# Neighbourhood attention with its position bias added in PSUM by an identity matmul instead of multiplied in after the exp

## Chip, cores and metric

One Trainium2 chip. The batch of 8 is split over its 8 cores, one sample each; all cores run the same program and exchange nothing. The metric is the device time of the slowest core, in microseconds (us).

## Reference

```python
def neighbourhood_attention(q, k, v, rpb):      # q, k, v: (B, T=64*64, H=8, dh=64)
    # each token at (row, col) attends to the clamped 8 x 16 window of the 64 x 64 grid
    s = einsum('bhjqd,bhijkd->bhjqik', q_row, k_band) * dh ** -0.5
    s = s + bias                                # rpb looked up by row and column distance
    s = where(col_ok, s, -inf)
    p = softmax(s over the window's keys)
    return einsum('bhjqik,bhijkd->bhjqd', p, v_band)

def reference(...):
    h = rmsnorm(x, norm_mix_g)
    proj = h @ w_in                             # 1024 -> 512 (u) + 3 * 512 (q, k, v)
    a = pool_mixer(u, w_pool, pool_scale)       # windows 2, 4, 8, 16, then 4 linear maps
    b = neighbourhood_attention(q, k, v, rpb)
    x = x + concat([a, b]) @ w_out
    h = rmsnorm(x, norm_mlp_g)
    x = x + square(relu(h @ w_up)) @ w_down
    return rmsnorm(x, final_g)
```

## The kernel before, in words

A core has 4096 tokens, 32 tiles of 128 tokens (two grid rows each). The kernel has two phases with all tiles in each. Phase A makes x plus the mixers' output and stores it; phase B is the MLP and the final norm. Every engine runs its instructions in the order in which the Python program emits them; waits between engines are derived from buffers (`Buf`).

Phase A runs nine steps s = 0 to 8 (`step`, L489). Step s < 8 projects the four tiles 4s to 4s+3: sixteen groups of eight matmuls of 512 columns (L341, L357), four each for u, k, v and q. Each group's PSUM bank (two banks, `big`, in turn) is evacuated by `copy_evac`, which is told to use DVE. Step s >= 1 finishes the tiles of step s-1. GpSimd makes the pooled means (`fin_pool`, L433, a chain of 19 operations), as soon as u is there. The attention of a tile is two units, one for each four heads (Q). A unit has four or five chunks of 128 keys (`pair_chunks`), taken in pairs; one pair is a "fill" (L378): four score matmuls of 64 rows and 128 columns for each chunk (L391), in two PSUM tiles S, one for even and one for odd heads, each with two copies; then two exps on ScalarE (L398) with the scale 0.125, into Pb; then one multiplication on DVE for each chunk (L403) with the table Ttab, the exp of the position bias (exp(-200) = 0 where a key is outside of the window). `attn_pv` (L409) multiplies probabilities with v and a column of ones (L417), and DVE divides (L420, L421). It is emitted one unit late, behind the second fill of the next unit. `attn_finish` transposes the result (L429) and `fin_wout` (L466) runs the output projection of the tile.

The projection groups of step s after u are "fillers": one is emitted behind each of the first eight fills, later one behind every second, and the output projections follow in the same list. After unit 2 come the four pooling matmuls (`fin_poolmm`, L458), after unit 3 the norms of the next four tiles on ScalarE (`prep_norm`, L318: square with a sum, Ln, Exp), and the step ends with the transposes of those tiles (`prep_T`, L324). In step 0 there is nothing to finish: the sixteen groups run, then norms and transposes for step 1.

The table is built before step 1 (`late_setup`, L482): w_out is loaded on GpSimd's queue, and nine pieces of the bias on SP's queue through two slots of xr (L486), each turned into a part of Ttab by an exp on ScalarE (L487).

Phase B (L590 on) has up and down projections with their own loads; it starts after a barrier.

Of the kernel before, what the change touches and what calls it, by code (L numbers as in the profile page):

```python
# [7 lines left out]
BF16 = mybir.dt.bfloat16  # L8
AF = mybir.ActivationFunctionType
ALU = mybir.AluOpType  # L10
# [157 lines left out]
def build_nc(stage="full"):  # L168
    nc = bass.Bass("TRN2", target_bir_lowering=False)

    def din(name, shape):
        return nc.dram_tensor(name, shape, F32, kind="ExternalInput").ap()
# [9 lines left out]
    btab = din("btab", [9, 128, 1024])  # L182
# [4 lines left out]
    out = nc.dram_tensor("out", [T, D], F32, kind="ExternalOutput").ap()  # L187
    x1s = nc.dram_tensor("x1s", [T, D], F32).ap()

    with ExitStack() as st:  # L190
        P = Prog(nc, st)
        big = [nc.alloc_psum_tensor("big%d" % i, [128, 512], F32) for i in range(2)]
        Tb = nc.alloc_psum_tensor("Tb", [128, 1024], BF16)
        Sb = [[nc.alloc_psum_tensor("S%d%d" % (par, s_), [128, 2, 2, 128], F32) for s_ in range(2)] for par in range(2)]
# [3 lines left out]
        b_Sb = [[Buf(), Buf()], [Buf(), Buf()]]  # L198
# [5 lines left out]
        A = Alloc(nc, "a_")  # L204
# [6 lines left out]
        ident = A("ident", [128, 128], BF16)  # L211
# [3 lines left out]
        gmix_sb = A("gmix", [128, 8], F32)  # L215
        invc_sb = A("invc", [128, 2, 4, 8], F32)
        eps_sb = A("eps", [128, 1], F32)
        Ttab = A("Ttab", [128, 9, 1024], BF16)
        qT = A("qT", [128, 2, 4, 512], BF16)
        kT = A("kT", [128, 3, 4, 512], BF16)  # L220
        Va = A("Va", [128, 3, 4, 8, 65], BF16)
        U = A("U", [128, 2, 4, 528], F32)
        xr = A("xr", [128, NXR, D], F32)
# [3 lines left out]
        Pb = A("Pb", [128, 2, 6, 4, 128], BF16)  # L227
# [10 lines left out]
        b_ident, b_wpool, b_ps, b_gmix, b_invc, b_eps = Buf(), Buf(), Buf(), Buf(), Buf(), Buf()  # L238
        b_win = [Buf() for _ in range(4)]
        b_wout = [Buf() for _ in range(8)]  # L240
        b_Ttab = [Buf() for _ in range(9)]
        b_stage = [Buf(), Buf()]
        b_q = [[Buf() for _ in range(4)] for _ in range(2)]
        b_k = [[Buf() for _ in range(4)] for _ in range(3)]
        b_v = [[Buf() for _ in range(4)] for _ in range(3)]
        b_U = [[Buf() for _ in range(4)] for _ in range(2)]
        b_hT = [Buf() for _ in range(4)]
        b_xa = [Buf() for _ in range(NXA)]
        b_xr = [Buf() for _ in range(NXR)]
# [3 lines left out]
        b_Pb = [[[Buf(), Buf()] for _ in range(6)] for _ in range(2)]  # L253
# [16 lines left out]
        for blk in (0, 2, 3, 1):  # L270
            P.dma("pool", lambda e, blk=blk: e.dma_start(out=w_in_sb[:, :, blk * 512:(blk + 1) * 512],
                                                         in_=w_in[:, blk * 512:(blk + 1) * 512].rearrange("(c p) n -> p c n", p=128)),
                  "win%d" % blk, writes=[b_win[blk]])
            for kc in range(8):
                P.op("dve", lambda e, blk=blk, kc=kc: e.tensor_scalar(out=w_in_sb[:, kc, blk * 512:(blk + 1) * 512], in0=w_in_sb[:, kc, blk * 512:(blk + 1) * 512],
                                                                      scalar1=gmix_sb[:, kc:kc + 1], scalar2=None, op0=ALU.mult),
                     reads=[b_gmix], writes=[b_win[blk]])
# [5 lines left out]
        def next_big():  # L283
            i = state["nb"] % 2
            state["nb"] += 1
            return big[i], b_big[i]

        def copy_evac(out_ap, in_ap, reads, writes, eng=None):
            if eng is None:
                eng = "act" if state["ev"] % 2 == 0 else "dve"  # L290
                state["ev"] += 1
            if eng == "act":
                return P.op("act", lambda e: e.copy(out=out_ap, in_=in_ap), reads=reads, writes=writes)
            return P.op("dve", lambda e: e.tensor_copy(out=out_ap, in_=in_ap), reads=reads, writes=writes)  # L294

        def rms_h(xt_ap, b_x, hslot, col):
# [37 lines left out]
        def proj_groups(s):  # L334
            sq, sk, su = s % 2, s % 3, s % 2

            def fm_group(oc):
                def run():
                    bank, bb = next_big()
                    for kc in range(8):  # L340
                        P.op("pe", lambda e, kc=kc, bank=bank: e.matmul(bank[:], lhsT=w_in_sb[:, kc, oc * 128:(oc + 1) * 128], rhs=hT[:, kc, :],  # L341
                                                                        start=(kc == 0), stop=(kc == 7)),
                             reads=[b_win[oc // 4]] + b_hT, writes=[bb], signal=(kc == 7))
                    j = oc % 4
                    if oc < 4:
                        copy_evac(U[:, su, j, 8:520], bank[:], [bb], [b_U[su][j]], eng="dve")
                    elif oc < 8:
                        copy_evac(qT[:, sq, j, :], bank[:], [bb], [b_q[sq][j]], eng="dve")
                    else:
                        copy_evac(kT[:, sk, j, :], bank[:], [bb], [b_k[sk][j]], eng="dve")  # L350
                return run

            def v_group(i):
                def run():
                    bank, bb = next_big()
                    for kc in range(8):
                        P.op("pe", lambda e, kc=kc, bank=bank: e.matmul(bank[:], lhsT=hT[:, kc, i * 128:(i + 1) * 128], rhs=w_in_sb[:, kc, 1536:2048],  # L357
                                                                        start=(kc == 0), stop=(kc == 7)),
                             reads=[b_win[3], b_hT[i]], writes=[bb], signal=(kc == 7))
                    copy_evac(Va[:, sk, i, :, 0:64], bank[:].rearrange("p (h d) -> p h d", h=8), [bb], [b_v[sk][i]], eng="dve")  # L360
                return run
            return [fm_group(oc) for oc in range(4)] + [fm_group(oc) for oc in range(8, 12)] + [v_group(i) for i in range(4)] + [fm_group(oc) for oc in range(4, 8)]

# [7 lines left out]
        def unit_fills(m, Q, pb):  # L371
            chunks = pair_chunks(m)
            sq = (m // 4) % 2
            qc0 = (m % 4) * 128
            ncp = (len(chunks) + 1) // 2

            def mk(cp):
                def run():  # L378
                    sset = state["sset"] % 2
                    state["sset"] += 1  # L380
                    cis = [ci for ci in (2 * cp, 2 * cp + 1) if ci < len(chunks)]
                    for ci in cis:
                        c, tid = chunks[ci]
                        sk = (c // 4) % 3
                        kc0 = (c % 4) * 128
                        for h4 in range(4):
                            h = 4 * Q + h4
                            j, par = h // 2, h % 2
                            last = (ci == cis[-1] and h4 >= 2)
                            P.op("pe", lambda e, par=par, ci=ci, h4=h4, sk=sk, j=j, kc0=kc0:  # L390
                                 e.matmul(Sb[par][sset][:, ci % 2, h4 // 2, :],  # L391
                                          lhsT=kT[par * 64:(par + 1) * 64, sk, j, kc0:kc0 + 128],
                                          rhs=qT[par * 64:(par + 1) * 64, sq, j, qc0:qc0 + 128], start=True, stop=True),
                                 reads=[b_k[sk][j], b_q[sq][j]], writes=[b_Sb[par][sset]], signal=last)
                    n = len(cis)
                    for par in range(2):
                        P.op("act", lambda e, par=par:
                             e.activation(out=Pb[:, pb, 2 * cp:2 * cp + n, par:4:2, :], in_=Sb[par][sset][:, 0:n, :, :], func=AF.Exp, scale=0.125),  # L398
                             reads=[b_Sb[par][sset]], writes=[b_Pb[pb][ci_][par] for ci_ in cis])
                    for ci in cis:  # L400
                        tid = chunks[ci][1]
                        P.op("dve", lambda e, ci=ci, tid=tid:
                             e.tensor_tensor(out=Pb[:, pb, ci, :, :], in0=Pb[:, pb, ci, :, :],  # L403
                                             in1=Ttab[:, tid, 4 * Q * 128:(4 * Q + 4) * 128].rearrange("p (h q) -> p h q", h=4), op=ALU.mult),
                             reads=[b_Ttab[tid]], writes=b_Pb[pb][ci])
                return run
            return [mk(cp) for cp in range(ncp)]

# [73 lines left out]
        def late_setup():  # L482
            for c in range(8):
                P.dma("pool", lambda e, c=c: e.dma_start(out=w_out_sb[:, c, :], in_=w_out[c * 128:(c + 1) * 128, :]), "wout%d" % c, writes=[b_wout[c]])
            for t in range(9):
                P.dma("sp", lambda e, t=t: e.dma_start(out=xr[:, t % 2, :], in_=btab[t]), "stage%d" % (t % 2), writes=[b_xr[t % 2]])  # L486
                P.op("act", lambda e, t=t: e.activation(out=Ttab[:, t, :], in_=xr[:, t % 2, :], func=AF.Exp), reads=[b_xr[t % 2]], writes=[b_Ttab[t]])  # L487

        def step(s):  # L489
            do_proj = s < 8  # L490
# [68 lines left out]
        for s in range(9):  # L559
            if s == 8:  # L560
                state["bar7"] = P.barrier()
            if s == 1:
                late_setup()
            step(s)
# [203 lines left out]
```

How the kernel before makes its waits and increments, by code:

```python
            def body(e):  # L120
                for fn, w, inc in self.ops[engname]:
                    for key, val in w:
                        e.wait_ge(self._sem(key), val)
                    ins = fn(e)
                    if inc is not None:
                        ins.then_inc(self._sem(inc[0]), inc[1])
                if engname == "sp":
                    for key, val in final_deps:
                        e.wait_ge(self._sem(key), val)
```

## Time and profile before

| | us |
|---|---|
| median of 3 runs | 1833.74 (1833.21 to 1834.91) |
| profiled execution, its own time | 1831.59 |
| its span (slowest core; the cores lie from 1822.0 to 1830.0) | 1830.0 |
| mean granted clock of TensorE, each core | 0.923 to 0.924 |
| PE busy | 1474.9 |
| DVE busy | 633.3 |
| ACT busy | 550.7 |
| POOL busy | 534.1 |

PE is TensorE, DVE VectorE, ACT ScalarE, POOL GpSimd, SP SyncE; PEld are weight loads. L403 is line 403 of the kernel. A matmul's duration includes its way through the pipeline, so the distance between the starts of two matmuls is what one costs. The granted clock is given as a share of 2.4 GHz: 0.50 is the level of 1.2 GHz. Times in the rows are counted from the start of the span.

### The profile page before, as it was taken

What the parts mean: (1) busy time and instruction counts of PE and PEld (TensorE: products, weight loads), DVE (VectorE), ACT (ScalarE), POOL (GpSimd) and SP (SyncE); (2) the same over time, 40 slices, a digit from 0 to 9 for tenths busy, and PEclk for the clock granted to TensorE, in tenths of its full rate; (3) what the DMA queues carried; (4) which work ended last, traced back from release to release, by engine and by line L of the source; (5) the groups of instructions that cost most, each with busy time, mean ns of one, the idle gap of its engine ahead of it and who ended that gap; (6) DMA issues with size and microseconds to landing.
All of it is one profiled execution on the core that took longest, in us unless ns stands there. A gap on an engine that the chain in (4) does not pass through costs nothing.

```text
span 1830.0 us, 31507 instructions; the slowest of 8 cores (1822.0 to 1830.0 us)
## 1 busy us (share of the span) xinstructions
PE 1474.9 (81%) x10730; PEld 893.2 (49%) x10848; DVE 633.3 (35%) x1128; ACT 550.7 (30%) x1162; POOL 534.1 (29%) x730
## 2 busy tenths in 40 slices
PE   0768877777777877277988988898898899889897
PEld 0324333434333333164665665466466556646664
DVE  2345646464646574132222122222222212222221
ACT  1244435252525244032132123213213322321321
POOL 1050404041313270141342243144124224313421
PEclk9979988888888897689999999999999999999999
DMA  8551231404030208992011011101101100110000
GB/s 142 115 173 62 78 99 41 139 1 139 10 129 24 70 31 167 189 188 74 13 36 47 13 36 47 46 2 47 47 13 35 47 17 31 47 47 13 13 24 24
DMA packets 36715, 114.99 MB, mean 63 GB/s; under 512 B 4432, under 2 KB 8528, under 8 KB 35536
## 3 DMA queue, kind: packets, MB, share of 16 engines
q1 hardware_dynamic: 25056, 89.70, 14.5%
q0 software_dynamic: 11504, 23.27, 8.3%
q8 instruction: 91, 1.49, 0.3%
q14 instruction: 64, 0.52, 0.1%
HBM read 102.67 MB, written 33.55 MB: 74 GB/s over the span
## 4 chain that ended last, share of the span: by engine, by line
PE 67%; ACT 10%; issue 9%; DVE 7%; DMA 3%; POOL 2%; another core or an unknown queue 1%; ACTq 0%; DVEq 0%; POOLq 0%; SPq 0%
PE big L681 24%; PE S L665 21%; PE big L341 8%; PE big L472 7%; DVE a_Pb L403 3%; PE S L391 2%; DMA a_w_in<-w_in 2%; ACT b_hb L613 2%; PE big L357 2%; ACT a_hb L297 1%; ACT a_Pb L398 1%; PE Tb L328 1%; ACT b_jb L613 1%; PE Vb L417 1%
## 5 line engine op out<-in xcount | busy, mean ns | idle before, releaser
L665 PE MATMUL S<-b_hT,b_w_up 128*128 128x256 bf16 x4096 | 489.8, 281 | 90.5 <-ACT b_rt L669 80.7
L672 POOL TENSOR_TENSOR b_upT<-b_rt 128x256 bf16<-128x256 f32 x512 | 332.5, 652 | 690.8 <-ACT b_rt L669 582.5
L665 PEld LDWEIGHTS S<-b_hT,b_w_up 128*128 128x128 bf16 x4096 | 406.9, 101 | 167.3 <-issue 106.8
L681 PE MATMUL big<-b_w_dn,b_upT 128*128 128x512 bf16 x2000 | 439.7, 379 | 5.4 <-DMA b_w_dn<-w_down 2.9
L681 PEld LDWEIGHTS big<-b_w_dn,b_upT 128*128 128x128 bf16 x2048 | 200.4, 98 | 241.3 <-issue 3.4
L398 ACT ACTIVATE a_Pb<-S 128x512 bf16<-128x512 f32 x368 | 169.6, 538 | 236.0 <-PE S L391 178.7
L403 DVE TENSOR_TENSOR a_Pb<-a_Pb,a_Ttab 128x512 bf16<-128x512 bf16 x312 | 186.7, 633 | 114.7 <-ACT a_Pb L398 114.6
L341 PE MATMUL big<-a_hT,a_w_in 128*128 128x512 bf16 x738 | 203.3, 429 | 19.9 <-DVE a_hT L294 7.6
L671 DVE TENSOR_SCALAR b_rt<-S 128x256 f32<-128x256 f32 x256 | 108.6, 424 | 303.2 <-PE S L665 274.9
L669 ACT ACTIVATE b_rt<-S 128x256 f32<-128x256 f32 x256 | 95.8, 380 | 345.2 <-PE S L665 288.5
L613 ACT ACTIVATE b_jb<-b_xb 128x1024 bf16<-128x1024 f32 x32 | 33.8, 1057 | 415.8 <-DVE b_xb L684 415.8
L684 DVE TENSOR_TENSOR b_xb<-b_xb,big 128x512 f32<-128x512 f32 x64 | 44.1, 689 | 331.9 <-PE big L681 331.9
L341 PEld LDWEIGHTS big<-a_hT,a_w_in 128*128 128x128 bf16 x768 | 77.8, 108 | 121.7 <-issue 60.6
L472 PE MATMUL big<-a_w_out,a_catT 128*128 128x512 bf16 x488 | 126.7, 416 | 5.2 <-issue 2.0
L367 POOL COPY a_U<-a_U 128x32 f32<-128x32 f32 x7 | 1.5, 209 | 405.5 <-DVE a_U L294 405.5
L391 PE MATMUL S<-a_qT,a_kT 64*128 64x128 bf16 x1248 | 69.5, 235 | 42.2 <-ACT a_Pb L398 42.1
L472 PEld LDWEIGHTS big<-a_w_out,a_catT 128*128 128x128 bf16 x512 | 51.5, 106 | 70.5 <-issue 26.4
L328 PE MATMUL Tb<-a_ident,a_hb 128*128 128x128 bf16 x256 | 24.0, 249 | 75.4 <-DVE a_hb L303 49.0
L391 PEld LDWEIGHTS S<-a_qT,a_kT 64*128 64x128 bf16 x1248 | 40.7, 101 | 81.6 <-issue 77.8
L627 DVE TENSOR_TENSOR b_xb<-b_xb,b_gfin 128x1024 f32<-128x1024 f32 x32 | 39.2, 1225 | 105.5 <-ACT b_xb L625 105.5
L622 DVE TENSOR_TENSOR b_hb<-b_xs,b_gmlp 128x1024 bf16<-128x1024 f32 x32 | 39.2, 1225 | 86.8 <-ACT b_xs L620 51.0
L475 DVE TENSOR_TENSOR a_xr<-a_xr,big 128x512 f32<-128x512 f32 x64 | 43.9, 686 | 56.3 <-PE big L472 55.9
(66 smaller groups left out, 944.6 us busy)
## 6 DMA issues: line engine op xcount, KB each, us to landing
a_xa<-x SPq DMA_DIRECT2D x32, 512.0 KB, 11.1
a_xr<-x SPq DMA_DIRECT2D x32, 512.0 KB, 8.0
x1s<-a_xr SPq DMA_DIRECT2D x32, 512.0 KB, 2.6
b_xb<-x1s SPq DMA_DIRECT2D x32, 512.0 KB, 3.9
out<-b_xb SPq DMA_DIRECT2D x32, 512.0 KB, 2.6
b_w_up<-w_up POOLq DMA_DIRECT2D x8, 1024.0 KB, 39.2
b_w_dn<-w_down POOLq DMA_DIRECT2D x8, 1024.0 KB, 43.3
a_xr<-btab SPq DMA_DIRECT2D x9, 512.0 KB, 4.5
```

The costliest lines, as they stand in the source:

```text
L341: P.op("pe", lambda e, kc=kc, bank=bank: e.matmul(bank[:], lhsT=w_in_sb[:, kc, oc * 128:(oc + 1) * 128], rhs=hT[:, kc, :], start=(kc == 0) ...
L391: e.matmul(Sb[par][sset][:, ci % 2, h4 // 2, :], lhsT=kT[par * 64:(par + 1) * 64, sk, j, kc0:kc0 + 128], rhs=qT[par * 64:(par + 1) * 64, s ...
L398: e.activation(out=Pb[:, pb, 2 * cp:2 * cp + n, par:4:2, :], in_=Sb[par][sset][:, 0:n, :, :], func=AF.Exp, scale=0.125),
L403: e.tensor_tensor(out=Pb[:, pb, ci, :, :], in0=Pb[:, pb, ci, :, :], in1=Ttab[:, tid, 4 * Q * 128:(4 * Q + 4) * 128].rearrange("p (h q) -> ...
L472: P.op("pe", lambda e, c=c, half=half, bank=bank: e.matmul(bank[:], lhsT=catT[:, c, i * 128:(i + 1) * 128], rhs=w_out_sb[:, c, half * 512: ...
L613: P.op("act", lambda e: e.activation(out=jout, in_=xt_ap, func=AF.Square, accum_out=ss2[:, col:col + 1]), reads=[b_x], writes=[jbuf, c_ss2 ...
L665: P.op("pe", lambda e, kc=kc, j=j, bkv=bkv: e.matmul(bkv, lhsT=w_up_sb[:, kc, j * 128:(j + 1) * 128], rhs=hT2[:, hs, kc, :], start=(kc == ...
L669: P.op("act", lambda e, r=r, bkv=bkv: e.activation(out=rt[:, r, :], in_=bkv, func=AF.Relu), reads=[bbk], writes=[c_rt[r]])
L671: P.op("dve", lambda e, r=r, bkv=bkv: e.tensor_scalar(out=rt[:, r, :], in0=bkv, scalar1=0.0, scalar2=None, op0=ALU.max), reads=[bbk], writ ...
L672: P.op("pool", lambda e, r=r, j=j: e.tensor_tensor(out=upT[:, j, :], in0=rt[:, r, :], in1=rt[:, r, :], op=ALU.mult), reads=[c_rt[r]], writ ...
L681: P.op("pe", lambda e, j=j, i=i, half=half, bank=bank: e.matmul(bank[:], lhsT=upT[:, j, i * 128:(i + 1) * 128], rhs=w_dn_sb[:, j, half * 5 ...
L684: P.op("dve", lambda e, sl=sl, half=half, bank=bank: e.tensor_tensor(out=xb[:, sl, half * 512:(half + 1) * 512], in0=xb[:, sl, half * 512: ...
```

## The change

The table holds the bias itself, loaded straight into Ttab (with a cast) on GpSimd's queue; ScalarE's exps of it are gone. q is scaled by 0.125 at its evacuation. Each fill starts with two matmuls of the identity with the table, one for each S tile, that write the bias into the bank; the score matmuls then accumulate onto it. The exp reads the sum, and DVE's multiplication is gone. The evacuations of u, q, k and v alternate between ScalarE and DVE (even-numbered ones on ScalarE).

```diff
-        Ttab = A("Ttab", [128, 9, 1024], BF16)
+        Ttab = A("Ttab", [128, 9, 8, 128], BF16)
...
-        def copy_evac(out_ap, in_ap, reads, writes, eng=None):
+        def copy_evac(out_ap, in_ap, reads, writes, eng=None, scale=None):
             if eng is None:
                 eng = "act" if state["ev"] % 2 == 0 else "dve"
                 state["ev"] += 1
             if eng == "act":
+                if scale is not None:
+                    return P.op("act", lambda e: e.activation(out=out_ap, in_=in_ap, func=AF.Copy, scale=scale), reads=reads, writes=writes)
                 return P.op("act", lambda e: e.copy(out=out_ap, in_=in_ap), reads=reads, writes=writes)
+            if scale is not None:
+                return P.op("dve", lambda e: e.tensor_scalar(out=out_ap, in0=in_ap, scalar1=scale, scalar2=None, op0=ALU.mult), reads=reads, writes=writes)
             return P.op("dve", lambda e: e.tensor_copy(out=out_ap, in_=in_ap), reads=reads, writes=writes)
...
-                        copy_evac(U[:, su, j, 8:520], bank[:], [bb], [b_U[su][j]], eng="dve")
+                        copy_evac(U[:, su, j, 8:520], bank[:], [bb], [b_U[su][j]])
                     elif oc < 8:
-                        copy_evac(qT[:, sq, j, :], bank[:], [bb], [b_q[sq][j]], eng="dve")
+                        copy_evac(qT[:, sq, j, :], bank[:], [bb], [b_q[sq][j]], scale=0.125)
                     else:
-                        copy_evac(kT[:, sk, j, :], bank[:], [bb], [b_k[sk][j]], eng="dve")
+                        copy_evac(kT[:, sk, j, :], bank[:], [bb], [b_k[sk][j]])
...
-                    copy_evac(Va[:, sk, i, :, 0:64], bank[:].rearrange("p (h d) -> p h d", h=8), [bb], [b_v[sk][i]], eng="dve")
+                    copy_evac(Va[:, sk, i, :, 0:64], bank[:].rearrange("p (h d) -> p h d", h=8), [bb], [b_v[sk][i]])
...
+                    n = len(cis)
+                    tids = [chunks[ci][1] for ci in cis]
+                    tstep = (tids[1] - tids[0]) if n == 2 else 1
+                    for par in range(2):
+                        tab_ap = Ttab[:, tids[0]:tids[-1] + 1:tstep, 4 * Q + par:4 * Q + par + 3:2, :]
+                        P.op("pe", lambda e, par=par, tab_ap=tab_ap: e.matmul(Sb[par][sset][:, 0:n, :, :], lhsT=ident[:], rhs=tab_ap, start=True, stop=False,
+                                                                             skip_group_check=True),
+                             reads=[b_ident] + [b_Ttab[t_] for t_ in tids], writes=[b_Sb[par][sset]], signal=False)
...
-                                          rhs=qT[par * 64:(par + 1) * 64, sq, j, qc0:qc0 + 128], start=True, stop=True),
+                                          rhs=qT[par * 64:(par + 1) * 64, sq, j, qc0:qc0 + 128], start=False, stop=True, skip_group_check=True),
...
-                             e.activation(out=Pb[:, pb, 2 * cp:2 * cp + n, par:4:2, :], in_=Sb[par][sset][:, 0:n, :, :], func=AF.Exp, scale=0.125),
+                             e.activation(out=Pb[:, pb, 2 * cp:2 * cp + n, par:4:2, :], in_=Sb[par][sset][:, 0:n, :, :], func=AF.Exp),
                              reads=[b_Sb[par][sset]], writes=[b_Pb[pb][ci_][par] for ci_ in cis])
-                    for ci in cis:
-                        tid = chunks[ci][1]
-                        P.op("dve", lambda e, ci=ci, tid=tid:
-                             e.tensor_tensor(out=Pb[:, pb, ci, :, :], in0=Pb[:, pb, ci, :, :],
-                                             in1=Ttab[:, tid, 4 * Q * 128:(4 * Q + 4) * 128].rearrange("p (h q) -> p h q", h=4), op=ALU.mult),
-                             reads=[b_Ttab[tid]], writes=b_Pb[pb][ci])
...
             for t in range(9):
-                P.dma("sp", lambda e, t=t: e.dma_start(out=xr[:, t % 2, :], in_=btab[t]), "stage%d" % (t % 2), writes=[b_xr[t % 2]])
-                P.op("act", lambda e, t=t: e.activation(out=Ttab[:, t, :], in_=xr[:, t % 2, :], func=AF.Exp), reads=[b_xr[t % 2]], writes=[b_Ttab[t]])
+                P.dma("pool", lambda e, t=t: e.dma_start(out=Ttab[:, t, :, :], in_=btab[t].rearrange("p (h q) -> p h q", h=8)), "tab%d" % t, writes=[b_Ttab[t]])
```

## Rows read from the trace of the kernel before

**Rows 1.** Stages: stretch, its length, engines' busy us, granted clock, DMA share, GB/s.

```profile
354.76:442.60 87.84, 67.20 (x555) 34.15 (x564) 46.71 (x86) 34.59 (x74) 22.31 (x20) 0.87 0.22 72
...
790.00:1830.00 1040.00, 935.45 (x6336) 621.82 (x6384) 244.22 (x412) 262.86 (x566) 332.49 (x512) 0.97 0.13 37
```

**Rows 2.** The page, part 5 (costliest groups).

```profile
L398 ACT ACTIVATE a_Pb<-S 128x512 bf16<-128x512 f32 x368 | 169.6, 538 | 236.0 <-PE S L391 178.7
L403 DVE TENSOR_TENSOR a_Pb<-a_Pb,a_Ttab 128x512 bf16<-128x512 bf16 x312 | 186.7, 633 | 114.7 <-ACT a_Pb L398 114.6
```

**Rows 3.** PE's waits from 85 to 745.3 us: for whom, us in total, times, longest.

```profile
PE S L391 <- ACT a_Pb L398: 42.1, 22, 7.6
PE Tb L429 <- DVE a_bt L421: 35.1, 24, 3.8
...
PE big L461 <- POOL a_pooled L448: 5.8, 2, 2.9
PE big L341 <- DVE a_kT L294: 5.6, 11, 1.8
```

**Rows 4.** Timeline around one fill, 362.2 to 362.9 us: start, length, instructions.

```profile
361.85 0.59 PE L341 MATMUL big<-a_hT,a_w_in 128*128 128x512 bf16 x2
362.37 0.23 PEld L391 LDWEIGHTS S<-a_qT,a_kT 64*128 64x128 bf16 x8 [0.42 <-issue]
362.38 0.40 PE L391 MATMUL S<-a_qT,a_kT 64*128 64x128 bf16 x8
...
362.71 0.39 PE L341 MATMUL big<-a_hT,a_w_in 128*128 128x512 bf16 x1
```

**Rows 5.** Timeline of PE from 351 to 441 us, with idle time before.

```profile
388.78 0.58 PE L461 MATMUL big<-a_pooled,a_w_pool 128*128 128x512 bf16 x1 [2.90 <-POOL a_pooled L448]
...
403.54 0.26 PE L391 MATMUL S<-a_qT,a_kT 64*128 64x128 bf16 x1 [5.26 <-ACT a_Pb L398]
...
404.73 3.19 PE L341 MATMUL big<-a_hT,a_w_in 128*128 128x512 bf16 x7 [0.33 <-issue]
...
420.35 0.38 PE L429 MATMUL Tb<-a_ident,a_bt 128*128 128x128 bf16 x4 [1.94 <-DVE a_bt L421]
...
427.15 0.64 PE L417 MATMUL Vb<-a_Va,a_Pb 128*128 128x65 bf16 x16 [0.39 <-DVE a_Pb L403]
428.83 0.47 PE L429 MATMUL Tb<-a_ident,a_bt 128*128 128x128 bf16 x4 [1.03 <-DVE a_bt L421]
```

**Rows 6.** Timeline of GpSimd from 354 to 395 us: the pooling chain's first and last.

```profile
363.43 0.21 POOL L367 COPY a_U<-a_U 128x32 f32<-128x32 f32 x1 [60.73 <-DVE a_U L294]
...
387.27 1.26 POOL L448 TENSOR_TENSOR a_pooled<-a_TBt,a_U 128x512 bf16<-128x512 f32 x1 [0.20 <-POOL a_TBt L446]
```

**Rows 7.** L403 in 362 to 389 and in 390 to 440 us: ns min/median/max.

```profile
L403 DVE TENSOR_TENSOR a_Pb<-a_Pb,a_Ttab x15: 411/1025/1489, 364.1 to 383.3; 128x512 bf16<-128x512 bf16 x15
...
L403 DVE TENSOR_TENSOR a_Pb<-a_Pb,a_Ttab x25: 413/421/427, 391.2 to 426.6; 128x512 bf16<-128x512 bf16 x25
```

**Rows 8.** Timelines of steps 0 and 1: ACT, DVE, PE, GpSimd, and the loads of w_out.

```profile
52.41 1.06 ACT L297 ACTIVATE a_hb<-a_xa 128x1024 bf16<-128x1024 f32 x1
...
85.33 0.69 DVE L294 CAST a_qT<-big 128x512 bf16<-128x512 f32 x1 [1.04 <-PE big L341]
...
94.18 3.15 PE L341 MATMUL big<-a_hT,a_w_in 128*128 128x512 bf16 x7 [1.01 <-DVE a_hT L294]
...
115.00 0.26 PE L391 MATMUL S<-a_qT,a_kT 64*128 64x128 bf16 x1 [7.60 <-ACT a_Pb L398]
...
65.91 4.26 POOL L484 DMA_DIRECT2D a_w_out<-w_out  x8 [0.25 <-issue]
...
128.01 1.27 POOL L448 TENSOR_TENSOR a_pooled<-a_TBt,a_U 128x512 bf16<-128x512 f32 x1
...
a_w_out<-w_out POOLq DMA_DIRECT2D x8, 256.0 KB, 11.8
```

**Rows 9.** PE's waits from 617.2 to 745.3 us.

```profile
PE Tb L429 <- DVE a_bt L421: 12.9, 8, 3.8
```

More of the change, by code:

```diff
@@ L392, in run @@
                                           lhsT=kT[par * 64:(par + 1) * 64, sk, j, kc0:kc0 + 128],
-                                          rhs=qT[par * 64:(par + 1) * 64, sq, j, qc0:qc0 + 128], start=True, stop=True),
+                                          rhs=qT[par * 64:(par + 1) * 64, sq, j, qc0:qc0 + 128], start=False, stop=True, skip_group_check=True),
                                  reads=[b_k[sk][j], b_q[sq][j]], writes=[b_Sb[par][sset]], signal=last)
-                    n = len(cis)
                     for par in range(2):
                         P.op("act", lambda e, par=par:
-                             e.activation(out=Pb[:, pb, 2 * cp:2 * cp + n, par:4:2, :], in_=Sb[par][sset][:, 0:n, :, :], func=AF.Exp, scale=0.125),
+                             e.activation(out=Pb[:, pb, 2 * cp:2 * cp + n, par:4:2, :], in_=Sb[par][sset][:, 0:n, :, :], func=AF.Exp),
                              reads=[b_Sb[par][sset]], writes=[b_Pb[pb][ci_][par] for ci_ in cis])
-                    for ci in cis:
-                        tid = chunks[ci][1]
-                        P.op("dve", lambda e, ci=ci, tid=tid:
-                             e.tensor_tensor(out=Pb[:, pb, ci, :, :], in0=Pb[:, pb, ci, :, :],
-                                             in1=Ttab[:, tid, 4 * Q * 128:(4 * Q + 4) * 128].rearrange("p (h q) -> p h q", h=4), op=ALU.mult),
-                             reads=[b_Ttab[tid]], writes=b_Pb[pb][ci])
                 return run
```

## The prediction, made before the changed kernel ran

> **What bounds the kernel now.** I read the granted clocks and spans first, then the stages, then the waits of TensorE, then one step of phase A instruction by instruction. The profiled execution took 1831.59 us, 2.15 us less than the median of the three timed runs; all 8 cores lie within 8 us and run at one mean clock, so nothing here is one core's trouble. Phase B (from 790 us on) is 1040 us with PE busy 935 and holds nothing that the change touches [rows 1]. Phase A's last matmuls are at 745 us. A steady step of it, which projects four tiles and finishes the four before, takes 85 to 88 us; one of 87.8 us has PE busy 67, DVE 47 and ACT 35 [rows 1]. So PE is the busiest engine, and the gaps in it are what can be won: 42.1 us for an exp (ScalarE held by the four norms of the next step), 35.1 for the scaled attention output that DVE makes, 5.8 for the pooling chain on GpSimd, 5.6 for evacuations of k [rows 3]. DVE's multiplication of the probabilities is 186.7 us of busy time [rows 2], yet PE waits for it by name almost never. It hurts by standing ahead of the small DVE operations in the queue, and it is slow when GpSimd works: median 1025 ns while the pooling chain runs, 421 ns after it [rows 7].
>
> The Trainium skill has a rule for that last point (SBUF — State Buffer, Who interferes with whom): a DVE operation with two SBUF inputs contends with GpSimd's reads. The trace agrees, with 1025 against 421 ns. By the rule the pooling chain would get a little shorter after the change.
>
> **What the change adds on PE.** 368 exps [rows 2] are 184 fills (a pair of score chunks): 128 with two chunks and 56 with one. Each gets two identity matmuls, of 512 or of 256 columns. Between the starts of two such projection matmuls lie 0.216 us (two of them span 0.59 us, one of them 0.38 [rows 4]), so a fill costs 0.432 or 0.216 us, and all of them 55.3 + 12.1 = 67 us at the full clock. Where the granted clock is at half (1.2 of 2.4 GHz) they cost double: seven projection matmuls then take 3.19 us where eight need 1.73 [rows 5].
> Second, changing between matmuls of 128 rows and score matmuls of 64 rows costs time. The last projection matmul starts at 362.07, its successor would be due at 362.28 and is seen at 362.38, with no weights loaded ahead; eight scores at 26 ns end at 362.59 and the next projection matmul starts at 362.71 [rows 4]. That is 0.1 us each way. Where a projection stands between fills the number of changes stays; where two fills follow each other directly, five times in a steady step, the change adds two: 5 x 0.2 = 1.0 us.
> The Trainium skill (TensorEngine Tiling (Array Packing), Key Properties) says that changing the tiling mode drains TensorE, not just changing the tile. The trace agrees, with those 0.1 us.
> That a score matmul now adds to its bank instead of overwriting it has no row. The projections accumulate seven times out of eight at 0.216 us, so I take nothing, between 0 and a doubling of 1248 x 26 ns = 32 us.
>
> **A steady step (s = 2 to 6), in three parts.**
> (a) From the last pooling input to the last pool matmul. GpSimd starts at 363.4 and ends its last subtraction at 388.5 [rows 6]; the pool matmul of that group starts at 388.78, after 2.90 us of waiting [rows 5]. Three units lie in this part: six full and three half fills, 3.25 us. Their cover is this wait, the waits for k (11 of half a us each [rows 3]) and the DVE queue, which the multiplications leave. In the two steps where GpSimd is last I take -0.1 us; in s = 2, 3, 6, 7, where the matmul waited for ACT's catT copy, +0.9 us. If GpSimd were no limit at all, the 3.25 us would be paid less 1.9.
> (b) From there to the end of the norms on ScalarE. Unit 3 pays 1.08 us and one more pair of changes, 0.2. PE is so idle before it today that the next 5 us run at half clock; with a shorter gap I give back 1.1 us on average, between 0 and 2.3. The two fills of unit 4 that fit before the stall of 5.26 us [rows 5] are hidden in it. Sum +0.2 us. ScalarE also gets half of the evacuations, 0.7 us each, but they stand behind exps that are already needed, on an engine that is busy 35 of 88 us.
> (c) From the stall to the transposes of the next input. Identities: a half fill of unit 4 and all of units 5 to 7, 3.47 us, and 1.1 more since about a third runs at half clock; three pairs of changes, 0.6. Given back: the 1.94 us wait for the attention output shrinks to about 0.6, since division and scaling alone are 1.03 us and 0.4 of PE work stands in between (-1.3); in the last unit the 0.39 us wait for the multiplication and part of the one before it (-0.5) [rows 5]; less half clock afterwards (-0.6). Sum 4.57 + 0.6 - 2.4 = +2.8 us.
> So a step gains 3.0 us plus (a): 5 x 3.0 + 3 x 0.9 - 2 x 0.1 = +17.5 us.
>
> **Start (s = 0, 1).** Today PE waits 7.60 us for exps, as ScalarE is still building the bias table from staged loads [rows 8]. That goes away, but little is won. The table's nine loads move behind eight loads of w_out on GpSimd's queue, issued from 65.9 us on and landing in about 12 us each [rows 8]; nine more of the like should be there by 100 to 112 us. And GpSimd's chain ends at 129.3 us [rows 8], 25 us after its input: PE then waits for that instead. Worse, the norms for s = 1 run on ScalarE at 52.4 us today, long before they are needed, while the last evacuation of step 0 is on DVE at 85.3 [rows 8]. With eight of the sixteen evacuations on ScalarE, in order, they can't start before 84.3 us; they take 7.5 us, the copies of the transposes queue behind them, and the first projection of s = 1 comes at 98.1 instead of 94.18 us: +3.9, which moves GpSimd's chain too. With that chain 0.8 us shorter the last pool matmul comes 0.3 us earlier than today. After it the step has more of half clock and had none of the 1.94 us waits: (b) +1.5, (c) +3.9, two changes more +0.8. Sum +5.9 us.
>
> **End of phase A.** s = 7 has no norms, and PE waits mostly for DVE: 12.9 us for the attention output in s = 7 and 8, up to 3.8 at once [rows 9]. Identities of units 3 to 7 5.4, changes 1.1, part (a) 0.9; given back 6.8 of waits and 2.0 of half clock: -1.4 us. In s = 8 there are no projections to hide behind; identities 3.25 are covered by ScalarE's exps in units 0 to 2, the rest pays 5.5 + 1.5 for changes + 0.7, less 3.2 of waits and 1.0 of clock: +3.5 us. The switch to phase B, 745 to 790 us, stays.
>
> **Sum.** 17.5 + 5.9 - 1.4 + 3.5 = 25.5 us: 1857 against 1831.6 profiled, 1859 against the median of 1833.7.
>
> **Rivals.**
> 1. The waits were worth more (ends faster). Mechanism: with DVE's queue empty, PE's gaps after the pool matmuls and behind each attention output get so short that the granted clock stays at its upper level. For it: steps run at 0.87 of the clock [rows 1], and every half-clock stretch follows a gap. Against it: the longest gap, 5.26 us behind the norms, stays. Price: (b) -1.0, (c) +0.3, (a) +0.5 for five steps, -1; start +1, s = 7 -5, s = 8 -1: about -6, so 1828. It decides if two of the three half-clock stretches of a step vanish.
> 2. Nothing is hidden (slower still). If scores that accumulate run at half their rate, or the identities fall where PE never waits: 67 us, 9 for changes, up to 32 for the scores, less some 15 of waits: 1895 to 1925.
> 3. The bias tables come late. PE itself now waits for them, with projections queued behind; until about 115 us GpSimd's chain hides it. A table that lands at 130 us would add 15: 1874.
> 4. The change doesn't move the bound: gains and identities cancel, 1830 to 1837.
>
> **How the numbers follow.** A measurement of this kernel tells about 0.2% from no change, 3.7 us. The forecast (slower by 8 to 45 us) gets 0.70, rival 1 0.11, rival 4 0.08, rival 2 0.06, rival 3 0.05. The low end is that of the small gains and losses, 1834; the high end takes in the upper bounds of (b) and (c), 1.5 to 3 us more in each of seven steps, and rival 3: 1880. Faster 0.11, same 0.08, slower 0.81.
>
> **What would show it.** Phase B unchanged at 1040 us. Steady steps of 87 to 92 us, PE waits for the attention output near 0.6 us, none for the multiplication. The identity matmuls 0.216 us apart, with 0.1 us before the scores. The pool matmul of the last group within 1 us of today's place after GpSimd's start. The first projection of s = 1 at 98 us and a wait for GpSimd of some 9 us behind it. Wrong if the steady steps get shorter than 85 us, or if the mean clock of the steps rises well above 0.88.

## The result and the profile after

The changed kernel takes 1838.66 us (median of 22 runs) against 1833.79 us for the kernel before in as many: the ratio is 1.003, with a 95% interval of 1.0017 to 1.0043. The forecast was 1859 us. The sign was right, and the loss of 5 us is a fifth of the 25 us forecast; it lies below the 8 to 45 us that had most of the chances. In some executions the cores of one die show a lower granted clock and take longer: the ratios leave those out, and no number from a trace here is read on such cores. The profiled execution took 1836.65 us, 5.1 us more than that of before.

The page of the changed kernel, parts 1 and 5 (columns as before):

```profile
PE 1530.1 (83%) x11216; PEld 905.9 (49%) x11216; DVE 418.4 (23%) x752; ACT 583.6 (32%) x1217; POOL 533.3 (29%) x739
...
L409 ACT ACTIVATE a_Pb<-S 128x512 bf16<-128x512 f32 x368 | 172.6, 536 | 163.5 <-PE S L403 162.1
...
L391 PE MATMUL S<-a_Ttab,a_ident 128*128 128x512 bf16 x368 | 101.9, 355 | 26.2 <-ACT a_Pb L409 25.9
```

DVE lost 215 us of busy time and PE gained 55. The 368 identity matmuls are there (L391 is their line in the changed kernel), and the multiplication is gone. PE's waits from 85 to 760 us, to be held against [rows 3]:

```profile
PE S L391 <- ACT a_Pb L409: 25.9, 11, 4.6
PE Tb L332 <- ACT a_hT L295: 21.0, 14, 4.8
PE Tb L434 <- DVE a_bt L426: 15.3, 18, 1.2
PE big L466 <- POOL a_pooled L460: 6.8, 1, 6.8
```

The wait for the exps fell from 42.1 to 25.9 us and that for the attention output from 35.1 to 15.3. The pieces of PE's timeline that answer to [rows 4, 5] and [rows 8]:

```profile
91.80 1.01 PE L332 MATMUL Tb<-a_ident,a_hb 128*128 128x128 bf16 x8 [4.75 <-ACT a_hT L295]
...
98.11 9.46 PE L345 MATMUL big<-a_hT,a_w_in 128*128 128x512 bf16 x32 [1.01 <-DVE a_hT L298]
107.41 0.59 PE L391 MATMUL S<-a_Ttab,a_ident 128*128 128x512 bf16 x2
...
134.37 0.58 PE L466 MATMUL big<-a_pooled,a_w_pool 128*128 128x512 bf16 x1 [6.80 <-POOL a_pooled L460]
```

```profile
373.71 0.59 PE L391 MATMUL S<-a_Ttab,a_ident 128*128 128x512 bf16 x2
374.24 0.40 PE L403 MATMUL S<-a_qT,a_kT 64*128 64x128 bf16 x8
374.56 1.90 PE L345 MATMUL big<-a_hT,a_w_in 128*128 128x512 bf16 x8
...
413.31 0.27 PE L391 MATMUL S<-a_Ttab,a_ident 128*128 128x256 bf16 x1 [4.31 <-ACT a_Pb L409]
...
414.43 3.16 PE L345 MATMUL big<-a_hT,a_w_in 128*128 128x512 bf16 x8
...
430.90 0.38 PE L434 MATMUL Tb<-a_ident,a_bt 128*128 128x128 bf16 x4 [0.53 <-DVE a_bt L426]
```

Step 1 begins where the working put it (98.11 us), with ScalarE's copy of the transposes 4.75 us late. Two identity matmuls and eight scores span 373.71 to 374.56 us: 0.432 + 0.1 + 0.21 + 0.1. The first scores wait for no table. The wait for the attention output that was 1.94 us is 0.53. What I had not expected is in the clock. Stretches of the changed kernel (length; busy us of PE, PEld, DVE, ACT and POOL; granted clock, DMA share, GB/s):

```profile
400.10:405.00 4.90, 4.90 (x57) 2.39 (x55) 1.01 (x3) 3.10 (x7) 0.00 (x0) 1.00 0.02 3
413.30:418.00 4.70, 4.48 (x20) 1.73 (x20) 1.05 (x4) 2.47 (x7) 0.00 (x0) 0.64 0.01 2
418.00:443.00 25.00, 22.85 (x227) 11.53 (x226) 7.32 (x16) 9.96 (x21) 0.00 (x0) 1.00 0.16 65
```

The same places of the kernel before: after the pool matmuls, after the stall behind the norms, and after the wait for the attention output:

```profile
388.70:393.80 5.10, 4.68 (x27) 2.18 (x29) 1.52 (x4) 2.65 (x5) 0.17 (x1) 0.50 0.00 0
403.50:408.30 4.80, 4.20 (x17) 1.82 (x20) 3.36 (x10) 1.92 (x5) 0.00 (x0) 0.50 0.00 0
429.50:434.00 4.50, 4.47 (x15) 1.77 (x15) 0.69 (x1) 0.48 (x1) 0.00 (x0) 0.68 0.01 4
```

Of these three stretches at half clock (1.2 of 2.4 GHz) only the one behind the stall is left, and it is shorter. A fourth, at the transposes between two steps, is there in both kernels. Over steps 2 to 6 the half clock is granted for 107 us before and for 59 us in the changed kernel (mean of 8 cores).

**Where the time went.** A mean over all 8 cores of marks that both traces have: start of the last set of eight transposes ahead of a step, start of the last pool matmul, issue of w_up's load, end of the output projections, first up projection of phase B. The last four rows are times from the start of the span, and their forecast is the sum of the terms up to there.

| mean of 8 cores, us | before | after | difference | forecast |
|---|---|---|---|---|
| up to the last transposes before step 2 | 180.0 | 187.2 | +7.2 | +5.9 |
| steps 2 to 6, part (a) | 184.3 | 185.7 | +1.4 | +2.5 |
| steps 2 to 6, parts (b) and (c) | 248.4 | 249.8 | +1.4 | +15.0 |
| from there to the issue of w_up's load (step 7) | 84.0 | 79.3 | -4.7 | -1.4 |
| issue of w_up's load | 696.6 | 702.0 | +5.3 | +22.0 |
| end of the output projections (step 8) | 743.8 | 742.8 | -1.0 | +25.5 |
| first up projection of phase B | 786.0 | 792.4 | +6.4 | +25.5 |
| whole span | 1826.0 | 1832.4 | +6.4 | +25.5 |

The matmuls of phase A end 1.0 us earlier than before, and phase B begins 6.4 us later. GpSimd's timeline shows what stands between, here on the slowest core of each run, the kernel before and then the changed one:

```profile
698.26 4.30 POOL L512 DMA_DIRECT2D b_w_up<-w_up  x8 [21.03 <-DMA x1s<-a_xr]
764.50 0.53 POOL L603 DMA_DIRECT2D b_ident<-ident  x1 [61.93 <-DMA b_w_up<-w_up]
```

```profile
703.21 4.31 POOL L516 DMA_DIRECT2D b_w_up<-w_up  x8 [19.38 <-DMA x1s<-a_xr]
770.77 0.54 POOL L607 DMA_DIRECT2D b_ident<-ident  x1 [63.25 <-DMA b_w_up<-w_up]
```

The load of w_up waits for all of step 7 and its last stores. It lands 62 to 63 us after the last of its eight issues, and phase B, which starts behind a barrier, waits for it: the load of its identity matrix goes out about half a us after that on both of these cores. Step 8's matmuls, some 50 us, run beside the load; the last stores of step 8 land before it on all cores, by 1 to 5 us before and by 8 to 13 us in the changed kernel. Phase B itself takes 1040 us in both.

### The profile page after: what moved, and what is told of

Same layout as the page of the kernel before. It is cut to its first block, busy times and chain, and to the rows that moved or that the text cites. A ratio compares the mean times of both kernels' runs of the same rounds, so it can differ in the third digit from the quotient of the medians.

```text
span 1835.1 us, 32008 instructions; the slowest of 8 cores (1830.1 to 1835.1 us)
## 1 busy us (share of the span) xinstructions
PE 1530.1 (83%) x11216; PEld 905.9 (49%) x11216; DVE 418.4 (23%) x752; ACT 583.6 (32%) x1217; POOL 533.3 (29%) x739
## 3 DMA queue, kind: packets, MB, share of 16 engines
q8 instruction: 94, 1.54, 0.3%
## 4 chain that ended last, share of the span: by engine, by line
PE 75%; ACT 9%; issue 6%; DVE 3%; DMA 3%; POOL 2%; another core or an unknown queue 1%; ACTq 0%; DVEq 0%; POOLq 0%; SPq 0%
PE big L685 24%; PE S L669 21%; PE big L345 10%; PE big L477 6%; PE S L391 3%; PE big L361 3%; PE S L403 2%; DMA a_w_in<-w_in 2%; ACT b_hb L617 2%; ACT a_hb L301 2%; PE Vb L422 2%; PE Tb L332 1%; ACT b_jb L617 1%; ACT a_hT L295 1%; PE Tb L652 1%
## 5 line engine op out<-in xcount | busy, mean ns | idle before, releaser
L669 PEld LDWEIGHTS S<-b_hT,b_w_up 128*128 128x128 bf16 x4096 | 405.9, 100 | 167.1 <-issue 108.1
L685 PE MATMUL big<-b_w_dn,b_upT 128*128 128x512 bf16 x2048 | 444.8, 379 | 1.1 <-DMA b_w_dn<-w_down 1.1
L391 PE MATMUL S<-a_Ttab,a_ident 128*128 128x512 bf16 x368 | 101.9, 355 | 26.2 <-ACT a_Pb L409 25.9
L477 PE MATMUL big<-a_w_out,a_catT 128*128 128x512 bf16 x512 | 118.4, 383 | 0.0
L477 PEld LDWEIGHTS big<-a_w_out,a_catT 128*128 128x128 bf16 x512 | 47.8, 99 | 57.8 <-issue 5.1
L403 PEld LDWEIGHTS S<-a_qT,a_kT 64*128 64x128 bf16 x1248 | 35.7, 95 | 67.1 <-issue 67.0
L403 PE MATMUL S<-a_qT,a_kT 64*128 64x128 bf16 x1248 | 68.1, 222 | 0.0
L652 PE MATMUL Tb<-b_ident,b_hb 128*128 128x128 bf16 x256 | 20.3, 224 | 51.8 <-issue 50.9
## 6 DMA issues: line engine op xcount, KB each, us to landing
a_w_in<-w_in POOLq DMA_DIRECT2D x4, 1024.0 KB, 25.5
```

Of the source, the lines that this page charges most:

```text
L391: P.op("pe", lambda e, par=par, tab_ap=tab_ap: e.matmul(Sb[par][sset][:, 0:n, :, :], lhsT=ident[:], rhs=tab_ap, start=True, stop=False, sk ...
L403: e.matmul(Sb[par][sset][:, ci % 2, h4 // 2, :], lhsT=kT[par * 64:(par + 1) * 64, sk, j, kc0:kc0 + 128], rhs=qT[par * 64:(par + 1) * 64, s ...
L477: P.op("pe", lambda e, c=c, half=half, bank=bank: e.matmul(bank[:], lhsT=catT[:, c, i * 128:(i + 1) * 128], rhs=w_out_sb[:, c, half * 512: ...
L669: P.op("pe", lambda e, kc=kc, j=j, bkv=bkv: e.matmul(bkv, lhsT=w_up_sb[:, kc, j * 128:(j + 1) * 128], rhs=hT2[:, hs, kc, :], start=(kc == ...
L685: P.op("pe", lambda e, j=j, i=i, half=half, bank=bank: e.matmul(bank[:], lhsT=upT[:, j, i * 128:(i + 1) * 128], rhs=w_dn_sb[:, j, half * 5 ...
```

## The experiments

Ratios are to the kernel before, timed on the same chip. The changed kernel stands at 1.003.

**1 and 2. The two halves of the change apart.** First the identity matmuls alone, added to the kernel before, where the scores overwrite what they write:

```diff
+                    for par in range(2):
+                        tab_ap = Ttab[:, tids[0]:tids[-1] + 1:tstep, 4 * Q + par:4 * Q + par + 3:2, :]
+                        P.op("pe", lambda e, par=par, tab_ap=tab_ap: e.matmul(Sb[par][sset][:, 0:n, :, :], lhsT=ident[:], rhs=tab_ap, start=True, stop=True,
+                                                                             skip_group_check=True), ...)
```

> The kernel before, with the identity matmuls added and nothing taken away: each fill first writes the (exp) table into its banks, and the scores overwrite it; DVE still multiplies. Theory A (the identities cost their full-clock price wherever PE has no gap, and what pays for them in the changed kernel is DVE's queue emptying and the half-clock stretches that go with it): about half of 67 + 7 us stays, 1869 us, between 1855 and 1885, and the steps keep their waits for DVE. Theory B (identities mostly disappear in gaps of PE by themselves): 1834 to 1842 us.

Measured: 1856.3 us, ratio 1.010 (1.007 to 1.013). Then the changed kernel without them, which leaves out the position bias and the mask:

```diff
-                    for par in range(2):
-                        tab_ap = ...
-                        P.op("pe", ... lhsT=ident[:], rhs=tab_ap, start=True, stop=False, ...)
...
-                                          rhs=qT[...], start=False, stop=True, skip_group_check=True),
+                                          rhs=qT[...], start=True, stop=True),
```

> The changed kernel without the identity matmuls (the position bias and the mask are left out of the scores, which overwrite their bank). Theory A: the DVE removal alone, 1808 us, between 1800 and 1815: some 30 us less than the changed kernel. Theory B: 1828 us or more, since removing DVE's work brought little and the identities cost little. If the half-clock stretches vanish because PE has more to do, their share comes back here (mean clock 183 to 690 us below 0.92); if they vanish because DVE's waits are gone, it stays near 0.94.

Measured: 1805.8 us, ratio 0.983 (0.980 to 0.985). So the rest of the change (DVE's multiplication gone, the table moved, the evacuations shared) is worth 1.7% by itself, and the identities cost 1.0% with DVE's multiplication in place and 2.0% without it. By the marks, the five steady steps take 432.7 us before, 447.2 with identities added, 409.9 with neither identities nor multiplication and 435.5 changed. The identities add 14.5 us to the one and 25.6 to the other, for 43 us of matmuls and 5 of changes between row modes. Theory A's 1808 for the second was 2 us off; the first lies at the low end of its 1855 to 1885, some 18 us above the kernel before, where half of 74 was expected. Theory B's 1834 to 1842 and 1828 or more are ruled out. The granted clock of the stretch from 183 to 690 us, first with identities and multiplication, then with neither (core 4 of each):

```profile
183.00:690.00 507.00, 430.99 (x3491) 202.85 (x3492) 275.25 (x488) 196.91 (x413) 150.18 (x141) 0.93 0.18 67
```

```profile
183.00:690.00 507.00, 413.00 (x3588) 206.70 (x3588) 120.28 (x234) 243.44 (x511) 154.34 (x154) 0.89 0.27 81
```

The kernel before has 0.88 there and the changed one 0.94. So the clock goes mainly with the identities: adding them alone gives 0.93, the rest of the change alone 0.89. The rest is not nothing, though. Over steps 2 to 6 the half clock is granted for 107 us before, 61 with the identities added, 85 with neither and 59 in the changed kernel: an emptied DVE queue, the reason that rival 1 gave, takes away 21 us by itself and next to nothing once the identities are in.

**3 and 4. The evacuations.** Alternating them in the kernel before, and keeping them on DVE in the changed one:

```diff
-                        copy_evac(U[:, su, j, 8:520], bank[:], [bb], [b_U[su][j]], eng="dve")
+                        copy_evac(U[:, su, j, 8:520], bank[:], [bb], [b_U[su][j]])
```

(and the same for q, k and v; run 4 is the reverse, with q's scale kept)

> The kernel before with only the evacuations of u, q, k and v alternating between ScalarE and DVE. Theory A: step 0's norms start late, so the first projection of s = 1 comes 3.9 us later; the waits for k and q (some 9 us) shrink: 1832 to 1838 us. Theory C (the sharing of the evacuations is what pays for the identities): 1815 us or less.

> The changed kernel with all evacuations on DVE. Theory A: DVE has room without its multiplications, and step 0 gets its 3.9 us back: 1832 to 1837 us, 0 to 6 us less than the changed kernel. Theory C: 1845 us or more.

Measured: 1854.1 us, ratio 1.009 (1.007 to 1.012), and 1843.2 us, ratio 1.0014 (0.9975 to 1.0053). The first is a miss of both theories, and its timeline says why:

```profile
99.51 2.75 PE L341 MATMUL big<-a_hT,a_w_in 128*128 128x512 bf16 x8 [0.22 <-issue]
117.27 5.79 PE L341 MATMUL big<-a_hT,a_w_in 128*128 128x512 bf16 x16 [15.02 <-ACT a_U L293]
```

ScalarE's evacuation of u in step 1 stands behind the nine exps of the bias table, which wait for their loads; PE gets no bank for 15.02 us. So in this order of instructions, sharing the evacuations costs that wait as long as the table needs ScalarE's exps. In steps 2 to 6 it gives 0.6 us in all (432.1 against 432.7 by the marks). With everything on DVE the changed kernel gets to step 2 at 183.2 instead of 187.2 us, and its steady steps take 435.0 instead of 435.5. The total of run 4, 1843.2 us, lies above Theory A's 1832 to 1837 and just below Theory C's 1845, and its interval is 14 us wide, so it decides nothing. Theory C falls by run 3, which is slower instead of 1815 or less, and by the steady steps of both.

**5. Does step 8 count?**

```diff
-                    for par in range(2):
+                    for par in ([0, 1, 0, 1] if m >= 28 else [0, 1]):
                         tab_ap = Ttab[...]
```

> The changed kernel with the identity matmuls of step 8 (tiles 28 to 31) issued twice: 32 more matmuls of 512 and 8 of 256 columns, 7.8 us at the full clock. Theory D (behind step 7 the load of w_up sets when phase B starts, so nothing in step 8 counts): same time as the changed kernel, within 2 us. Theory E (the end of phase A's matmuls sets it): 7 to 10 us more.

Measured: 1839.8 us, ratio 1.0007 (0.9993 to 1.0021), no slower than the changed kernel. The output projections end 7.5 us later, at 750.3 us, and the total does not move: theory D.

**6. The price of a second copy.** The same edit for tiles 4 to 23:

> The changed kernel with the identity matmuls of the five steady steps (tiles 4 to 23) issued twice: 8.6 us more of PE at the full clock in each, 43 in all. Theory A: all but the 0.9 us in front of the stall behind the norms is paid, 33 to 40 us more than the changed kernel. Theory B: 15 us more at most.

Measured: 1892.9 us, ratio 1.027 (1.021 to 1.033). By the marks, on cores 0 to 3, the five steps take 476.4 us, 40.9 more for 43 us of matmuls: just above Theory A's 33 to 40. The span of these cores is 44 us longer. The first copy of the same matmuls, with its changes between row modes, cost 25.6 us. Where the difference comes from can be read from the traces of steps 2 to 6 (us, mean of the cores; PE is idle while no matmul is in flight):

| | time | PE idle | granted half clock | PE busy in it |
|---|---|---|---|---|
| kernel before | 432.7 | 93.5 | 106.7 | 82.0 |
| run 1, identities added | 447.2 | 73.1 | 60.9 | 53.8 |
| run 2, neither | 409.9 | 83.1 | 85.3 | 58.1 |
| changed kernel | 435.5 | 63.7 | 59.4 | 50.3 |
| run 6, identities twice | 476.4 | 57.1 | 66.4 | 57.4 |

Half of the last column is, as an estimate, what the half clock costs, since matmuls take twice as long at it (seven projection matmuls span 3.19 us there [rows 5], eight 1.90 us at the full clock). The time less the idle time and less that half is 298 us before and in run 2, 347 in run 1 and in the changed kernel, and 391 in run 6: the identities add 49 and their second copy 44, which is their full-clock price (48 and 43). So the discounts are accounted for. Added to the kernel before, the identities fill 20 us of PE's idle time and win 14 us of clock; added to run 2, 19 and 4. The second copy still fills 7 us of idle time but loses 4 to the half clock.

**7 and 8. The load of w_up earlier.** The marks of PE, ScalarE and DVE that the load waits for are read after unit 4 of step 7, when no instruction reads or writes the memory under w_up any more:

```diff
-            if s == 8:
-                state["bar7"] = P.barrier()
...
                 pend_pv = (m, Q, pb)
+                if s == 7 and k == 4:
+                    state["bar7"] = [(e_, P.count[e_]) for e_ in ("pe", "act", "dve")]
```

> The changed kernel with the load of w_up waiting only for what is done by the end of unit 4 of step 7 (when the projections that read the memory under it have run) and no longer for all of step 7 and its stores. Theory D: the load is issued some 20 us earlier and phase B starts as much earlier, until the matmuls of step 8 are the last: 1816 to 1824 us. Theory E: no change.

> The kernel before with the same early load of w_up. Theory D: 1812 to 1820 us, the same gain of 15 to 20 us; beside the same edit of the changed kernel it then counts steps 0 to 8 and not 0 to 7. As the last matmul of step 8 is 2 us earlier in the changed kernel, the changed one then is as fast or faster by up to 2 us. Theory E: no change.

Measured: 1828.7 us, ratio 0.993 (0.990 to 0.997), and 1828.4 us, ratio 0.993 (0.990 to 0.995). Right in kind and about half in size. In the changed kernel the load goes out 18.1 us earlier (mean of 8 cores) and phase B starts 10.3 us earlier (782.1 us by the marks). GpSimd's timeline and DVE's waits from 690 to 755 us, on the slowest core:

```profile
684.06 4.30 POOL L516 DMA_DIRECT2D b_w_up<-w_up  x8 [0.42 <-ACT a_Pb L409]
756.12 0.53 POOL L607 DMA_DIRECT2D b_ident<-ident  x1 [67.76 <-issue]
...
DVE a_xr L480 <- DMA a_xr<-x: 15.0, 1, 15.0
```

The load now meets the four reloads of x for the residual of step 8: they land after a median of 31.3 us instead of 10.1, and DVE waits 15.0 us for one. Step 8 ends at 750.0 instead of 742.8 us, its last stores land after the load of w_up on every core, and phase B is released about 1 us behind them: step 8 with its stores has become the limit. In the kernel before, phase B starts 8.9 us earlier than without the edit, at 777.1 us, 5 us ahead of the changed kernel, but takes 1044.8 us instead of 1040, with more waiting for w_down, so that the totals are level.

**9 to 12. Towards a better kernel.** Step 0's evacuations back on DVE; the four norms one by one behind units 2 to 5; both with the early load; and, for comparison, the last two edits on the kernel before.

```diff
-                if k == 3 and s + 1 < 8:
-                    prep_norm(s + 1)
+                if 2 <= k <= 5 and s + 1 < 8:
+                    rms_h(xa[:, (4 * (s + 1) + k - 2) % NXA, :], b_xa[(4 * (s + 1) + k - 2) % NXA], k - 2, k - 2)
```

> The changed kernel with step 0's evacuations on DVE again, all later ones alternating. If the alternation costs only what it does in step 0 (norms for step 1 behind ScalarE's evacuations), the first projection of step 1 comes 3 to 4 us earlier and all later steps with it: 1834 to 1837 us, level with the kernel before. If GpSimd's chain hid the loss anyway, no change.

> The changed kernel with the four norms of the next step emitted one by one behind units 2 to 5 instead of together behind unit 3. If the stall of PE for ScalarE (25.9 us in all) and the half clock behind it come from the norms standing together, seven steps get 3 to 4 us shorter each: 1812 to 1818 us. If ScalarE's total work is what counts, no change.

> The changed kernel with the three edits together: step 0 on DVE, norms spread, early load of w_up. If they add up: 24 + 10 + 3 us less than the changed kernel, 1800 to 1806 us. If step 8 is the bound again once the load is early, 5 us less of that.

> The kernel before with norms spread and the early load of w_up: the same two limits lifted without the bias change. If the bias change is neutral in the steps, it ends beside the changed kernel with all three edits, within 4 us (1800 to 1808). If DVE's queue becomes what PE waits for once ScalarE is out of the way, it is 8 us or more behind.

Measured:

| kernel | us | ratio | 95% interval |
|---|---|---|---|
| changed, step 0 on DVE | 1835.3 | 0.9991 | 0.9978 to 1.0005 |
| changed, norms spread | 1810.5 | 0.985 | 0.982 to 0.988 |
| changed, all three edits | 1791.9 | 0.975 | 0.972 to 0.977 |
| before, norms spread and early load | 1796.7 | 0.977 | 0.975 to 0.980 |

Step 0 on DVE takes the changed kernel level with the one before. With the norms spread, steady steps fall from 87.1 to 82.0 us, more than the 3 to 4 us expected, and PE's wait for the exps is no longer among the longest. All three edits together do more than I added up, 47 us less than the changed kernel against the 37 forecast; 3.8 us of that lie in the steady steps (81.2 us each), and why is open. The kernel before with two of the edits is 4.7 us behind, between the 4 and the 8 that were to decide. With the same spreading PE waits longer there for DVE's output, but the five steady steps take 405.6 us against 405.9, so the bias change is neutral in them; the rest arises behind them, 3.1 us up to phase B and 2.4 in it. The first waits of PE from 91 to 690 us, changed kernel with all three edits and then the kernel before with two:

```profile
PE Tb L332 <- ACT a_hT L295: 16.2, 13, 1.2
PE Tb L434 <- DVE a_bt L426: 12.4, 15, 1.1
```

```profile
PE Tb L429 <- DVE a_bt L421: 34.0, 27, 2.6
PE Tb L328 <- ACT a_hT L293: 16.2, 13, 1.2
PE S L391 <- ACT a_Pb L398: 11.8, 17, 7.3
```

The version with all three edits is the fastest here, 2.5% ahead of the kernel before; nearly all of that comes from the spread norms and the early load, as run 12 has 2.3% without the bias change.

## Why the prediction was right or wrong

**Right, with their numbers.** The identity matmuls cost 0.216 us each where PE is at its full clock, and each change between 128 and 64 rows 0.1 us. The start went as worked out: first projection of step 1 at 98.11 us (98.1 forecast), late by ScalarE's queue, no wait for the table, a wait for GpSimd of 6.8 us (some 9 forecast) that swallows the stall removed there. Part (a) of the five steady steps grew by 1.4 us against 2.5. The pooling chain did get a little shorter: its 128x512 subtractions, up to 1.54 us before, take 1.28 at most. The wait for the attention output shrank to 0.53 us (0.6 forecast). What removing DVE's multiplication gives (b) and (c) was right in size too: I took 3.5 us a step, and run 2 against the kernel before shows 18.3 us in five steps, 3.7 each. Accumulating scores cost nothing that shows (eight of them still span 0.40 us).

**The term that failed** is the clock in parts (b) and (c). I charged the identities 1.3 us in (b) and 5.2 in (c), 6.5 a step; run 2 against the changed kernel shows 19.7 us in five steps, 3.9 each. That is 13 us of the 19 us error. The working let the identities double their price where the clock was at half (+1.1 in (c)), as if the clock of the kernel before were a property of those places. It is not: with the identities in, PE has fewer and shorter gaps, and the half clock is granted less often, as run 1 shows without any other part of the change. In the prediction's terms, half clock stood in (b) and (c) with -1.1, +1.1 and -0.6, together -0.6 us a step. In the traces PE's busy time at half clock in these parts fell from 56.6 to 24.7 us over the five steps, worth 3.2 us a step by the estimate of run 6. The difference is 13 us. The idle time of PE there fell by 16.2 us where the working had some 13, and that was nearly made up by 2 us more of full-clock work.

**The path through the end.** The sentence "The switch to phase B, 745 to 790 us, stays." took for granted that it starts when step 8's matmuls end, and put step 8 on the path with +3.5 us. Run 5 shows that 7.5 us more in step 8 cost nothing. The working had the hint: last matmuls of phase A at 745 us, phase B from 790 us on. I read the 45 us between as a fixed switch and didn't ask which release begins it. The end of step 7 counts instead, and step 7 gave back 4.7 us, not 1.4.

**The sum.** +7.2 + 1.4 + 1.4 - 4.7 = +5.3 us to the issue of w_up; 1.1 more come between there and phase B, and +6.4 is also the difference of the mean spans (1826.0 to 1832.4 us). The forecast was 5.9 + 2.5 + 15.0 - 1.4 + 3.5 = 25.5. That the sign came out right rests on the start: without its +7.2 us the changed kernel would be level.

**The rivals.** Rival 1 was half right: two of three half-clock stretches did vanish, and the mean clock of the steps rose from 0.88 to 0.94, which the prediction itself named as a sign that it is wrong. It got 0.11 since I thought of it as an effect of DVE's waits alone; its 1828 us was too low. Rivals 2 and 3 fell: the steps grew by 3 us and not by 60, and no matmul waited for the table. Rival 4, gains and identities nearly cancelling, is the nearest to what happened.

## What to carry to other kernels

Work added to TensorE can cost less than its full-clock price where it fills gaps: here 48 us of it cost 14.5 or 25.6. The filled idle time was worth 20 and 19 us of the discount, the clock 14 and 4 (estimates). The next copy paid nearly the full price (40.9 of 43), so here the discount was had only once. Before pricing a stage, find what its end releases: a load that waits for the stage before can make a whole stage free. And work shared out to an in-order engine waits behind whatever is queued there, which is why the same evacuations cost a wait of 15 us with the table's exps ahead, some 4 us with the norms of step 1 behind them, and nothing that shows in the steady steps.

## What the runs showed of the hardware that I had not expected

- The mean granted clock from 183 to 690 us was 0.88 and 0.89 without the identity matmuls and 0.93 and 0.94 with them, the first of each pair with DVE's multiplication. Added matmul work of 48 us took the time at half clock in steps 2 to 6 from 107 to 61 us.
- With the eight loads of w_up issued 18.1 us earlier (mean of 8 cores), what waits for them and for the last stores was released only 11.6 us earlier. Reloads of x issued beside them landed after a median of 31.3 us instead of 10.1, and one kept DVE waiting for 15.0 us.
